# Two steps of a recurrence in four quarters of the array, with lane 0 on the other half, and the work around them reordered

## The edit

- `values` and `solutions` take both lanes in one sequence of products (`crossed`). Lane 1 writes to the half it reads, lane 0 to the other half; ScalarE therefore copies lane 0's result with two copies of 64 partitions that cross over (`move`), and lane 1's with one copy as before.
- The values go to the second bank of each lane (`B_of`) instead of the first, and the matmul for the decays no longer waits for their copy (`av_set`), only for the masked products (`g_set`). Both lanes' values come after the fifth outer step.
- On ScalarE, lane 0's solutions are copied inside the first outer step, between the copy of the unturned half and the turned one.
- On VectorE, norm parts 0 and 1 move from the start of a turn to the end of the one before it, part 2 behind the third outer step, part 5 behind the fourth; lane 0's transitions come before the second outer step.

```diff
@@ -669,9 +669,9 @@
             def decays(g):
                 cs = slice(g * 2 * P, (g + 1) * 2 * P)
-                for a in range(2):
-                    if g:
-                        pe.wait_ge(lq[a]["av_set"], g)
+                if g:
+                    for q in lq:
+                        pe.wait_ge(q["g_set"], g)
                 mm(ps[:, 4], tri_i, L_[:, :, cs], start=True, stop=True)
...
@@ -709,21 +709,23 @@
...
-            def each(place):
+            def crossed(place, made):
                 for j in range(4):
-                    for u in range(2):
-                        last = place(j, j // TT, j % TT, half(u))
-                return last
-            def value_part(g, a):
-                q = lq[a]
+                    for a in (1, 0):
+                        for u in range(2):
+                            last = place(j, j // TT, j % TT, a, half(u), half(u if a else 1 - u))
+                        if j == 3:
+                            last.then_inc(lq[a][made], 1)
+            def values(g):
                 if g >= EARLY:
                     pe.wait_ge(fill_copied, g - EARLY + 1)
-                pe.wait_ge(q["g_set"], g + 1)
-                each(lambda j, h, t, u: mm(A_of(a)[u, half(j)], G[g % 2][u, a, 1, t, 0, h], V_[u, t, columns(g, a, h)],
-                                           start=True, stop=True)).then_inc(q["av_made"], 1)
+                for q in lq:
+                    pe.wait_ge(q["g_set"], g + 1)
+                crossed(lambda j, h, t, a, u, v: mm(B_of(a)[v, half(j)], G[g % 2][u, a, 1, t, 0, h], V_[u, t, columns(g, a, h)],
+                                                    start=True, stop=True), "av_made")
             def quarters(place):
@@ -755,11 +757,10 @@
             def solutions(g):
                 pe.wait_ge(ixt_set, 5 * (g + 1))
-                for a in (1, 0):
-                    q = lq[a]
+                for q in lq:
                     pe.wait_ge(q["av_set"], min(g + 2, GROUPS))
-                    each(lambda j, h, t, u: mm(B_of(a)[u, j * P:(j + 1) * P], XT[g % 2][u, a, half(j)], LK[u, :, t * D + at(g, a, h):t * D + at(g, a, h) + HD],
-                                               start=True, stop=True)).then_inc(q["uhw_made"], 1)
+                crossed(lambda j, h, t, a, u, v: mm(B_of(a)[v, j * P:(j + 1) * P], XT[g % 2][u, a, half(j)], LK[u, :, t * D + at(g, a, h):t * D + at(g, a, h) + HD],
+                                                    start=True, stop=True), "uhw_made")
             def chunks_of(g, a):
@@ -938,13 +939,12 @@
...
                     products(s + 1, 1)
-                    value_part(s + 1, 0)
                 else:
...
                 if more:
-                    value_part(s + 1, 1)
+                    values(s + 1)
                 if s + 2 < GROUPS:
...
@@ -964,8 +964,7 @@
...
             fill(7)
-            for a in range(2):
-                value_part(0, a)
+            values(0)
             fill(7)
...
@@ -1305,23 +1304,26 @@
...
+            def move(dst, src):
+                nc.scalar.copy(dst[half(1)], src[half(0)])
+                return nc.scalar.copy(dst[half(0)], src[half(1)])
             def value_part(g, a):
...
                 act.wait_ge(q["av_made"], g + 1)
-                nc.scalar.copy(L_[:, :, (2 * g + a) * P:(2 * g + a + 1) * P].rearrange("p t (h c) -> p h t c", h=2),
-                               ps[:, 4 + 2 * a, 0:2 * P].rearrange("p (h t c) -> p h t c", h=2, t=TT)).then_inc(q["av_set"], 1)
-            def move(dst, src):
-                nc.scalar.copy(dst[half(1)], src[half(0)])
-                return nc.scalar.copy(dst[half(0)], src[half(1)])
-            def outer(g, l):
+                dst = L_[:, :, (2 * g + a) * P:(2 * g + a + 1) * P].rearrange("p t (h c) -> p h t c", h=2)
+                src = ps[:, 5 + 2 * a, 0:2 * P].rearrange("p (h t c) -> p h t c", h=2, t=TT)
+                (nc.scalar.copy(dst, src) if a else move(dst, src)).then_inc(q["av_set"], 1)
+            def outer(g, l, aside=None):
...
                     nc.scalar.copy(XT[g % 2][:, 0], ps[:, 0, T:2 * T]).then_inc(xt_kept, 1)
+                    if aside:
+                        aside()
                     act.wait_ge(ix_turned, 4 * g + l)
...
@@ -1343,12 +1345,12 @@
...
-            def solutions(g):
-                for a in (1, 0):
-                    q = lq[a]
-                    act.wait_ge(q["uhw_made"], g + 1)
-                    nc.scalar.copy(UHW[:, a], ps[:, 5 + 2 * a].rearrange("p (j n c) -> p j n c", j=4, n=2)).then_inc(q["uhw_set"], 1)
+            def solutions(g, a):
+                q = lq[a]
+                act.wait_ge(q["uhw_made"], g + 1)
+                src = ps[:, 5 + 2 * a].rearrange("p (j n c) -> p j n c", j=4, n=2)
+                (nc.scalar.copy(UHW[:, a], src) if a else move(UHW[:, a], src)).then_inc(q["uhw_set"], 1)
             def outputs(g):
@@ -1377,10 +1379,10 @@
...
                 if s:
-                    solutions(s - 1)
+                    solutions(s - 1, 1)
+                outer(s, 1, (lambda: solutions(s - 1, 0)) if s else None)
                 if s == 7:
                     keep_gate(3)
-                outer(s, 1)
                 if s == 7:
...
@@ -1407,19 +1409,19 @@
...
                     keep_gate(0)
-                if more:
-                    value_part(s + 1, 0)
                 outer(s, 5)
...
                 if more:
-                    value_part(s + 1, 1)
                     first(s + 1)
+                    for a in (1, 0):
+                        value_part(s + 1, a)
                 if s + 2 < GROUPS:
...
             squares(GROUPS - 2)
-            solutions(GROUPS - 1)
+            for a in (1, 0):
+                solutions(GROUPS - 1, a)
             keep_gate(GROUPS - 1)
...
@@ -1858,25 +1860,24 @@
...
                 inner(s, 1)
-                norm(0)
                 outer(s, 1)
-                norm(1)
                 inner(s, 2)
...
                     transitions(s - 1, 1)
+                    transitions(s - 1, 0)
                 outer(s, 2)
                 if s:
-                    transitions(s - 1, 0)
                     state(s - 1, 1)
                 inner(s, 3)
-                norm(2)
                 if s:
...
                 outer(s, 3)
+                norm(2)
                 norm(3)
...
                 outer(s, 4)
+                norm(5)
                 if more:
...
@@ -1884,8 +1885,10 @@
...
                     first_block(s + 1, 1)
-                norm(5)
-            for part in range(6):
+                if s:
+                    for part in range(2):
+                        group_norm(s - 1, part)
+            for part in range(2, 6):
                 group_norm(GROUPS - 2, part)
...
```

## The computation

```python
def _rwkv7_step(state, inp):
    r_t, w_t, k_t, v_t, a_t, b_t = inp
    sa = jnp.einsum('bhij,bhj->bhi', state, a_t)
    state = (state * w_t[:, :, None, :]
             + sa[..., None] * b_t[:, :, None, :]
             + v_t[..., None] * k_t[:, :, None, :])
    y = jnp.einsum('bhij,bhj->bhi', state, r_t)
    return state, y
...
    y = _rwkv7_scan(rh, decay.reshape(B, S, H, N), kh, vh, -kk, kk * ah)
    mu = jnp.mean(y, axis=-1, keepdims=True)
    var = jnp.mean(jnp.square(y - mu), axis=-1, keepdims=True)
    yn = ((y - mu) * lax.rsqrt(var + GN_EPS)).reshape(B, S, C) * lnx_w + lnx_b
    bonus = (jnp.sum(rh * kh * r_k, axis=-1, keepdims=True) * vh).reshape(B, S, C)
    return ((yn + bonus).astype(x.dtype) * g) @ w_o
```

## Where the time went without the edit

| | us |
|---|---|
| time, median of 3 runs (2512.79 to 2513.96) | 2513.01 |
| the profiled execution's own time | 2513.06 |
| its span | 2511.1 |
| TensorE busy | 2458.4 (98%) |
| VectorE busy | 1423.7 (57%) |
| ScalarE busy | 1067.6 (43%) |
| GpSimd busy | 128.1 (5%) |

### Its profile

One profiled execution on the slowest core, in us unless ns is written; L12 is line 12 of the kernel. 1 busy time (PEld: TensorE's weight loads), 2 busy tenths in 40 slices (PEclk: granted clock), 3 DMA queues, 4 the chain that ended last, 5 costly groups with the idle time before them and its releaser, 6 DMA issues.

```text
span 2511.1 us, 39441 instructions
## 1 busy us (share of the span) xinstructions
PE 2458.4 (98%) x15550; PEld 2014.7 (80%) x15550; DVE 1423.7 (57%) x1743; ACT 1067.6 (43%) x1330; POOL 128.1 (5%) x166
## 2 busy tenths in 40 slices
PE   8999999999999999999999999999999999999997
PEld 5888788877788888888887788888788888888886
DVE  6688557676745445454445644665744445454445
ACT  4454344443444444443334444453544444443332
POOL 1000234430000000000000000000000000000000
PEclk9999999999999999999999999999999999999999
DMA  6566411155666666666665656445566666666663
GB/s 226 173 200 203 133 41 37 35 186 195 197 188 191 188 189 189 186 184 196 193 195 188 203 193 193 142 166 170 180 188 190 189 189 189 187 196 215 195 195 129
DMA packets 225435, 440.87 MB, mean 176 GB/s; under 512 B 13472, under 2 KB 23744, under 8 KB 224224
## 3 DMA queue, kind: packets, MB, share of 16 engines
q1 hardware_dynamic: 221760, 417.38, 53.8%
q0 software_dynamic: 3552, 21.73, 2.7%
HBM read 436.96 MB, written 2.10 MB: 175 GB/s over the span
## 4 chain that ended last, share of the span: by engine, by line
PE 92%; DVE 5%; ACT 1%; issue 1%; DMA 0%; POOL 0%; DVEq 0%; ACTq 0%; POOLq 0%
PE ps L567 25%; PE ps L569 25%; PE ps L568 25%; PE ps L859 2%; PE ps L741 1%; DVE big L1636 1%; DVE wlo L1622 1%; PE ps L1069 1%; PE ps L751 1%; PE ps L1041 1%; PE ps L708 1%; PE ps L657 1%; PE ps L803 1%; DVE alo L2004 1%; PE ps L849 1%
## 5 line engine op out<-in xcount | busy, mean ns | idle before, releaser
L1208 ACT CAST whi<-raw 128x1024 fp32r<-128x1024 f32 x752 | 790.3, 1052 | 1169.9 <-PE ps L569 1076.7
L1622 DVE TENSOR_TENSOR wlo<-raw,whi 128x1024 fp32r<-128x1024 f32 x558 | 680.4, 1224 | 630.5 <-ACT whi L1208 628.6
L567 PE MATMUL ps<-whi,ahi 128*128 128x512 f32 x2172 | 852.2, 392 | 8.5 <-DVE wlo L1622 8.5
L569 PE MATMUL ps<-whi,alo 128*128 128x512 f32 x2172 | 845.7, 389 | 0.0
L568 PE MATMUL ps<-wlo,ahi 128*128 128x512 f32 x2172 | 845.1, 389 | 0.0
L567 PEld LDWEIGHTS ps<-whi,ahi 128*128 128x128 f32 x2172 | 407.8, 188 | 95.9 <-issue 12.3
L569 PEld LDWEIGHTS ps<-whi,alo 128*128 128x128 f32 x2172 | 407.7, 188 | 85.7
L568 PEld LDWEIGHTS ps<-wlo,ahi 128*128 128x128 f32 x2172 | 407.9, 188 | 84.1 <-issue 1.0
L1949 DVE TENSOR_TENSOR wlo<-raw,whi 128x1024 fp32r<-128x1024 f32 x197 | 241.2, 1224 | 260.2 <-ACT whi L1208 260.2
L567 PE MATMUL ps<-whi,hThi 128*128 128x512 f32 x672 | 261.6, 389 | 0.0
L569 PE MATMUL ps<-whi,hTlo 128*128 128x512 f32 x672 | 261.5, 389 | 0.0
(11 more groups left out here) (293 smaller groups left out, 1907.6 us busy)
## 6 DMA issues: line engine op xcount, KB each, us to landing
raw<-w_gate SPq DMA_DIRECT2D x176, 512.0 KB, 3.6
raw<-w_up SPq DMA_DIRECT2D x176, 512.0 KB, 3.6
raw<-w_down SPq DMA_DIRECT2D x176, 512.0 KB, 3.9
raw<-w_k SPq DMA_DIRECT2D x32, 512.0 KB, 3.9
raw<-w_r SPq DMA_DIRECT2D x32, 512.0 KB, 4.3
raw<-w_v SPq DMA_DIRECT2D x32, 512.0 KB, 3.8
raw<-w_o SPq DMA_DIRECT2D x32, 512.0 KB, 4.7
raw<-kv_k SPq DMA_DIRECT2D x32, 512.0 KB, 3.8
```

Of the source, the lines that this page charges most:

```text
L567: mm(o, hi[:, k, tok], whi[:, s, k2, :], start=(k == 0), stop=False)
L569: last = mm(o, lo[:, k, tok], whi[:, s, k2, :], start=False, stop=(k == kt - 1))
L1208: nc.scalar.copy(whi[:, s], raw[:, s]).then_inc(hi_done, 1)
L1622: V.tensor_tensor(wlo[:, s], raw[:, s], whi[:, s].bitcast(F32), ALU.subtract).then_inc(split_done, 1)
```

## Expected

TensorE, full but for a few waits in the recurrence of about 228 us, was taken to carry most of the chain; gains of 5.6, 2.4, 2.5 and 1.5 us, about 12 us, gave 2501 us, range 2495 to 2508.

## Timing with the edit

Run time stayed within half a per cent, down by 0.19%.

The changed kernel takes 2508.29 us (median of 14 runs, 2506.34 to 2510.65) against 2512.72 us (14 runs, 2511.9 to 2513.96): 4.4 us less, a ratio of 0.9981 with a 95% interval of 0.9974 to 0.9988. About 12 us had been forecast.

What follows compares the result with a forecast made beforehand.

Steps and rivals of the forecast that it cites:

- The turn's end: End of each turn: joint values in four quarters, 0.56 us copy wait gone; 0.8 us off seven turns, 5.6 us.
- The turn's start: Start of each turn: solutions halved from 1.81 us, norm part moved away, ScalarE's copies limiting; 0.4 us in six turns, 2.4 us.
- The middle: Third inner to last state step: norm parts of 0.60 and 0.47 us leave the chain; 0.5 us in five turns, 2.5 us.
- the way to slower: Norm parts 2 and 3 before the fourth mask, GpSimd, lane 0's doubled copies: some 3 us a turn, near 2522; slower 0.05.
- The end of the recurrence: At the end: the last solutions and the seventh group's earlier norm give perhaps 1.5 us.

## Review

### Why the prediction missed

The forecast was 2501 us, 12 us faster; 2508.29 us was measured, 4.4 us faster. It was faster, as forecast, but by less than 0.2%, to which the forecast had given a chance of 0.11. The gross gains came; two losses that were not in the sum took more than half of them back, 6.8 of 11.2 us. The main one: in two of the eight turns VectorE's short norm operations, moved ahead of the fourth mask (VectorE's work between the fourth inner and the fourth outer step), stood still while GpSimd worked, up to 1.46 us for an operation that takes 0.17 alone, and TensorE waited some 2 us each time. With GpSimd's two finishing blocks (the three operations that complete a group's output) moved out of these turns, and the loads behind them with them, the kernel took 2502.65 us. The second: a gate's copy on ScalarE slipped behind five others in the last turn and held TensorE for 2 us; with that copy put back alone it took 2504.63 us. With both it took 2501.49 us, 11.2 less than before, so the forecast time was reached only with both losses taken out.

The recurrence has eight turns, 0 to 7.

- **The turn's end: values jointly, in the other bank, and no wait for their copy.** Forecast 0.8 us in seven turns, 5.6 us. The traces show 1.06 us in six turns, 6.35 us. The seventh has no decays behind its values, so no wait was there to drop, and where lane 0's values had stood TensorE waited 0.32 us for the fifth mask. Right, with the term a little small.
- **The turn's start: solutions in half the time, the norm parts away, ScalarE setting the pace.** Forecast 0.4 us in six turns, 2.4 us. The solutions went from 1.81 to 1.05 us, and turns 1 to 6 gained 3.63 us. In turns 2 to 5, where it was some 0.6 us each, the gain came with the norm parts: with VectorE's old order put back it was gone there, within 0.02 us, though the solutions stayed short. The forecast took the norm part there at 1.22 us. That was a wait already: in the kernel before, the operation ran from 409.84 to 411.06 us and a multiplication of GpSimd from 409.76 to 411.03, and in its new place it takes 0.17 us in seven of eight turns. But the forecast looked at the common turn and not at the last, where fills wait for gate copies. There the change had let a copy of 0.58 us fall behind the whole of ScalarE's first outer step. That cost 1.99 us. A wait of 1.5 us for lane 0's values, less what the shorter solutions save, cost another 0.46, and turn 7 lost 2.45 us.
- **The middle: norm part 2 off the chain.** This is the step that failed. The forecast took 0.5 us net in five turns, 2.5 us, counting that some comes back since VectorE has hardly a gap; what the norm parts would hold up in their new place stood in the sum at nothing. The stretch from the third to the fourth inner step did gain 2.5 us in turns 2 to 5 and 1.05 in turn 7. But in turns 3 and 4 the next stretch, up to the fourth outer step, lost 3.94 us, and in turn 7 it lost 1.01, so that the middle lost 1.4 us where 2.5 had been forecast as gained. The prediction had named this as the way to slower, with some 3 us in each turn; it came with 2 us in two turns and 1 in a third. In turns 2, 5 and 6 the same seven operations stood in the same order and the stretch kept its 2.52 us. It is long only where GpSimd still works beside them: in turns 3 and 4 a finishing block pushes the two operations of the bonus under the norm, and in turn 7 an operation of the norm took 1.18 us beside the last of such a block. With the blocks moved out of turns 3 and 4, operations of 1.26 to 1.45 us took 0.17.
- **The end of the recurrence.** Forecast 1.5 us, measured 1.25 us from the last outer step to the program's end. With VectorE's old order put back this part took 1992.38 us, 0.07 less than before, so nearly all of the gain comes with the earlier norm and not with the last solutions.
- **VectorE's part alone.** With VectorE's order put back as it was before, the kernel took 2508.31 us, as the changed one did, so by the medians the half of the change on VectorE came to nothing, with runs that scatter by 4 to 5 us. Its trace and that of the changed kernel show what cancels. The new order gained 2.4 us at the starts of turns 2 to 5, 0.4 from the second to the third inner step, 3.4 from there to the fourth, and 1.2 behind the last outer step, and it lost 4.6 at the fourth mask. That leaves 2.9 us for the new order, which the medians don't show; with one trace of each kernel this isn't settled.

Still open: from the second to the third inner step, turns 1 to 5 took 2.29 us longer, in waits that the profile calls issue (4.4 us of TensorE's waits in the recurrence, 2.0 before). They fell in other turns in each trace, and came to 2.6 us with VectorE's order put back; what releases them no row shows, and it wasn't tried. Nor was another place for the copy of lane 0's values, whose wait of 1.5 us in turn 7 stayed in every variant of the changed kernel.

### What to carry to other kernels

Before moving small work of one engine into a gap, look at which other engine is busy in that gap: the same seven operations held TensorE some 2 us longer beside GpSimd's work and not at all elsewhere. A time read from a trace can already hold such a wait, as the 1.22 us did that were 0.17. When one copy in an in-order queue is moved, go through the special turns too, first and last, since a copy that waits for nothing in the common turn can hold the whole array in the one where it is needed. And a forecast for a loop has to be made for each kind of turn, not by one turn times their number.

### What the runs showed of the hardware

An operation of VectorE on 8 values per partition, all in SBUF, took 0.17 us alone and 1.26 to 1.46 us on the chain in turn 4, beside GpSimd's multiplication and addition of 128x512 (1.04 and 1.26 us). In the six traces 64 such operations took over 0.3 us, at most 1.58, and each ended 0.02 to 0.04 us behind an operation of GpSimd of that size. Some began up to 0.5 us ahead of it, while GpSimd issued a DMA: L1605 at 416.64, L501 at 417.01. In the kernel before, the norm operation of 1.22 us that began at 409.84 (L1827) stood beside this one:

```profile
409.76 1.27 POOL L481 TENSOR_TENSOR big<-big 128x512 f32<-128x512 f32 x1 [12.25 <-ACT big L1259]
```

The reductions beside did not stand still: L1834 took 0.65 us, of which GpSimd worked 0.41, and 0.64 us in the run where it didn't. The Trainium skill, "SBUF — State Buffer", section "Who interferes with whom", has it that a VectorE instruction with two SBUF inputs contends with a GpSimd instruction that reads SBUF, that the one which comes second is blocked until the other is done, and that a reduction doesn't contend. The trace agrees in two of its rows: 1.26 us for the two-input L1610, which began 0.02 us behind L502, and 0.65 us for the reduction. Two inputs weren't needed here, though: the one-input L1605 stood still as well, for 1.45 us.

Two lanes in four quarters took 0.69 us for the 32 instructions of the values, 64x64 each, where one lane in two quarters had taken 0.68 us for 16: on TensorE the second lane came for nothing. ScalarE pays for it with two copies of 0.36 and 0.37 us for lane 0's values, where one of 0.37 had done.
